# A decoder layer on eight cores: a reordered prologue, six staging buffers for the sample rows, half of the weight casts one tile later, and the sample loads ahead of the next rows

**Trace summary.** One profiled execution on the slowest core, in us unless ns is written; L12 is line 12 of the kernel. 1 busy time (PEld: TensorE's weight loads), 2 busy tenths in 40 slices (PEclk: granted clock), 3 DMA queues, 4 the chain that ended last, 5 costly groups with the idle time before them and its releaser, 6 DMA issues.

```text
span 1988.6 us, 32419 instructions; the slowest of 8 cores (1953.8 to 1988.6 us)
## 1 busy us (share of the span) xinstructions
PE 1492.9 (75%) x10050; PEld 785.9 (40%) x10050; DVE 1032.0 (52%) x1647; ACT 862.5 (43%) x1665; POOL 560.4 (28%) x752
## 2 busy tenths in 40 slices
PE   2569758658756778875868788896778788878886
PEld 1334434324323334443534344443444334435543
DVE  3627446335525677741224677752336677743443
ACT  2436536323313456653412565653334556644321
POOL 3313223131121223430111223443331223434411
PEclk9789889888878899997988899997898889998998
DMA  9477798794333735446797624448773644438855
GB/s 192 76 153 132 122 135 118 139 173 153 126 103 95 149 59 93 91 114 158 171 210 195 150 44 90 84 125 249 210 211 99 138 85 86 107 106 254 245 171 180
DMA packets 129670, 277.79 MB, mean 140 GB/s; under 512 B 14544, under 2 KB 87568, under 8 KB 110288
## 3 DMA queue, kind: packets, MB, share of 16 engines
q0 software_dynamic: 32320, 187.25, 45.5%
q1 hardware_dynamic: 97184, 88.47, 14.7%
HBM read 351.32 MB, written 55.02 MB: 204 GB/s over the span
## 4 chain that ended last, share of the span: by engine, by line
PE 42%; DMA 21%; DVE 13%; issue 11%; ACT 7%; POOL 3%; SPq 2%; DVEq 1%; ACTq 0%; POOLq 0%
PE psb L102 35%; DMA spx<-stg 6%; PE psb L101 4%; PE psb L105 3%; DVE cacc L130 3%; DMA slab<-cv 2%; DMA slab<-wcat 2%; SPq L152 2%; DVE t L120 1%; DMA s_h0n<-sts 1%; DMA slab<-ck 1%; DMA mv_p<-vf 1%; DMA ssm_s<-s_h0n 1%; DVE s_cacc L130 1%; ACT E L117 1%
## 5 line engine op out<-in xcount | busy, mean ns | idle before, releaser
L102 PE MATMUL psb<-hT,slab 128*128 128x512 bf16 x2560 | 608.7, 390 | 18.6 <-DVE CBm L120 12.6
L102 PEld LDWEIGHTS psb<-hT,slab 128*128 128x128 bf16 x2560 | 250.7, 100 | 316.2 <-issue 54.6
L130 DVE SCALAR_TENSOR_TENSOR cacc<-cext,cwT,cacc 128x512 f32<-128x512 f32 x288 | 231.0, 810 | 27.0 <-POOL cext L133 5.1
L120 POOL TENSOR_TENSOR xdd<-xdt,ecd 128x512 bf16<-128x512 bf16 x64 | 69.0, 1079 | 407.1 <-DVE xdt L120 298.3
L102 PE MATMUL psb<-slab,hT 128*128 128x512 bf16 x512 | 133.0, 411 | 39.8 <-DMA slab<-wcat 28.3
L130 DVE SCALAR_TENSOR_TENSOR MT<-E,CBm 128x512 bf16<-128x512 f32 x128 | 103.3, 818 | 109.1 <-ACT E L117 107.6
L117 ACT ACTIVATE gt<-psb 128x512 f32<-128x512 f32 x96 | 56.5, 597 | 202.4 <-PE psb L102 202.2
L102 PE MATMUL psb<-ysT,slab 128*128 128x512 bf16 x512 | 121.9, 397 | 7.3 <-DMA slab<-wb 7.3
L152 POOL DMA_DIRECT2D slab<-wb x70 | 39.5, 565 | 252.4 <-PE psb L102 187.5
L117 ACT ACTIVATE cacc<-psb,cbT,cwT 128x512 f32<-128x512 f32 x96 | 74.9, 780 | 74.9 <-PE psb L102 68.3
L102 PE MATMUL psb<-SelR,lhsE 108*128 108x512 bf16 x136 | 53.6, 394 | 67.2 <-ACT E L117 65.3
(11 more groups left out here) (318 smaller groups left out, 2834.9 us busy)
## 6 DMA issues: line engine op xcount, KB each, us to landing
slab<-wcat POOLq DMA_DIRECT2D x76, 1024.0 KB, 12.4
slab<-wb POOLq DMA_DIRECT2D x70, 1024.0 KB, 7.3
wb<-wcat POOLq DMA_DIRECT2D x16, 1024.0 KB, 14.3
s_h0n<-sts SPq DMA_DIRECT2D x64, 256.0 KB, 5.7
ssm_s<-s_h0n SPq DMA_DIRECT2D x64, 256.0 KB, 5.5
xt<-xp SPq DMA_DIRECT2D x22, 512.0 KB, 7.8
slab<-ck POOLq DMA_DIRECT2D x8, 1024.0 KB, 13.7
slab<-cv POOLq DMA_DIRECT2D x8, 1024.0 KB, 13.6
```

The source lines that it names most:

```text
L102: return self.e.matmul(out, lhsT=lhsT, rhs=rhs, start=start, stop=stop)
L120: return Dry() if self.e is None else self.e.tensor_tensor(out=out, in0=in0, in1=in1, op=op)
L130: return Dry() if self.e is None else self.e.scalar_tensor_tensor(out=out, in0=in0, scalar=scalar, in1=in1, op0=op0, op1=op1)
```

**Old kernel.**

| | us |
|---|---|
| device time, median of 3 runs | 1992.64 (1979.16 to 2078.29) |
| profiled execution, device time | 1990.35 |
| its span on the slowest core (core 1) | 1988.6 |
| spans of the 8 cores | 1953.8 to 1988.6 |
| TensorE / VectorE / ScalarE / GpSimd busy | 1492.9 / 1032.0 / 862.5 / 560.4 |

**Task.**

```python
h = _rmsnorm(x, norm_w)
proj = jnp.einsum('bld,de->ble', h, w_in)
u_pool, z_pool, z_ssd, xbc, dt_raw, q, z_att, gate_logits = jnp.split(proj, _split_points(), axis=-1)
...
y_pool = _pool_mixer(pool_ext, pos0, w_pool_grp, pool_scale) * jax.nn.silu(z_pool)
...
xbc_c = jax.nn.silu(_causal_dwconv(conv_ext, conv_w, conv_b))
...
y_ssm, h_new = _ssd_scan(xs, dt, A, Bm, Cm, h0)
...
y_att = _mem_attention(q, mem_k, mem_v) * jax.nn.silu(z_att)
gates = jax.nn.sigmoid(gate_logits.astype(jnp.float32)).astype(x.dtype).reshape(b, L, N_BRANCH, D_MODEL)
merged = (gates[:, :, 0] * (y_pool @ w_pool_out)
          + gates[:, :, 1] * (y_ssd @ w_ssd_out)
          + gates[:, :, 2] * (y_att @ w_att_out))
x_out = x + merged @ w_out
```

**Modification.**

1. **Constants.** GpSimd builds `lhsE`, `mask_p` and the zeros of `hst` before it waits for the first rows; `SelR` is made by VectorE (`dve_sel`: two small additions and one copy of 128 x 4096 from `ident_f`).
2. **Chunks.** The sample's rows get a buffer of their own (`xs_t`) and are loaded right after the norm's weights, ahead of the seven small parameter loads. The memory chunks' squares, means and roots are issued after the fourth convolution block of seam 0 and their norms and transposes between blocks 4 to 7, not after ride X0.
3. **Staging.** `STG_OF` gives each of the 18 rides one of six places; the copy waits for the last ride of the same place only (or for what lay there before). Keys go through `kf0`, `kf1` and `stgB`, values through `kvf`; waits on their writes are put where the places are used again.
4. **Casts.** Tile 0 casts rows 8 to 15 of `wb` in its even slots; rows 0 to 7 are cast in eight slots of tile 1, and tile 0's merge loads these eight slabs (G00 to G10) from `wcat`.
5. **SyncE's order.** The copy of old pooling rows (`pool_s<-stp`) moves from the prologue to behind the memory outputs. In each merge the sample's first loads stand ahead of the rows: `s_stc(0)` and two `s_xin` in merge 0, four `s_p` in merge 1, all `s_h0n` of the ring and both groups in merges 2 and 3, where the first group follows two `s_h0n` loads and not three.

```diff
@@ build
+    STG = {"A": (stg, "stg_out"), "B": (stg2[1], "stgB_out"), "F": (stgF, "stgF_out"), "C": (xr[0], "stgX_out"), "D": (cacc[2], "stgX_out"), "P": (p32, "stgX_out")}
+    STG_OF = dict(zip(SLABS, "ACAAFBAFBAFBAFADAP"))
+    def ride_out(name):
+        return at(STG[STG_OF[name]][1], name)
@@ load_slabs, cast_slab
-                if key[0] != "M" and SLABS.index(key[0]) >= 18 and key[1] >= 0:
-                    src, row = wb_d, SLABS.index(key[0]) - 18
+                row_ = SLABS.index(key[0]) - 18 if key[0] != "M" else -1
+                if row_ >= 0 and (key[1] or row_ >= 8):
+                    src, row = wb_d, row_
...
-        if row >= 2:
-            e.wait_ge(*at("wb%d_out" % (row % 2), row - 2))
+        order = list(range(8, 16)) + list(range(8))
+        n = order.index(row)
+        if n >= 2:
+            e.wait_ge(*at("wb%d_out" % (order[n - 2] % 2), order[n - 2]))
@@ pool_slot
-        if t == 0:
-            cast_slab(e, s)
+        if t == 0 and s % 2 == 0:
+            cast_slab(e, 8 + s // 2)
+        if t == 1 and s < 12 and s % 3 < 2:
+            cast_slab(e, s // 3 * 2 + s % 3)
@@ dve_sel
+        w = CBm.a(0, [1, 32])
...
+        e.cp(SelR.a(0, [128, 32], [1, 128]), CBm.a(0, [1, 32], [0, 128])).then_inc(*mark("D_hi", "sel", 2))
@@ act_mem
-                    if wi:
+                    if wi == 0:
                         e.wait_ge(*at("xn", "mem", 1))
+                        e.wait_ge(*at("rowsX_out", "X0"))
@@ act_yT
-            e.wait_ge(*at("kv0_out", 1))
-            e.wait_ge(*at("kv1_out", 1))
+            for mc in range(2):
+                e.wait_ge(*at("h%d_out" % mc, "mv"))
...
-                e.wait_ge(*at("stg_out", "AP3"))
+                e.wait_ge(*ride_out("QU3"))
@@ act_q
-        else:
-
-            e.wait_ge(*at("kv1_out", 1))
-            e.wait_ge(*at("kvb", 1, 1, 1))
+            if i8 >= 6:
+                e.wait_ge(*ride_out("X3"))
+        elif i8 >= 2:
+            e.wait_ge(*at("kv1_out", 0))
+            e.wait_ge(*at("kvb", 0, 0, 1))
@@ pe_seam (the other engines' seams alike)
+                if n in (5, 6) and t == 0:
+                    pe_norm(e, "mem", n - 5)
...
             pe_ride(e, "X0")
-            for j in range(2):
-                pe_norm(e, "mem", j)
@@ act_ride
-        if n:
-            e.wait_ge(*at("stg_out", RIDE[n - 1]))
+        place = STG_OF[name]
+        earlier = [x for x in RIDE[:n] if STG_OF[x] == place]
+        if earlier:
+            e.wait_ge(*ride_out(earlier[-1]))
...
-        e.act(stg.a(0), pf[bd.of(*key)].a(0), AF.Silu if name[:2] in ("AP", "ZS") else AF.Copy).then_inc(*free(*key))
+        e.act(STG[place][0].a(0, [1, 512]), pf[bd.of(*key)].a(0), AF.Silu if name[:2] in ("AP", "ZS") else AF.Copy).then_inc(*free(*key))
@@ sp_merge
+        def rows():
+            if t < 3:
+                sp_nextnorm(e, t, 0)
+            sp_out_in(e, t)
```

More of the change, by code:

```diff
@@ L423, in pool_setup @@
         e.asel(gt_p.a(0), gt_p.a(0), [[-1, 128]], ALU.is_gt, 0.0, 0, 1).then_inc(*mark("const", "tri"))
+        e.memset(lhsE.a(0), -1.0).then_inc(*nxt())
+        e.wait_ge(*last())
+        e.asel(lhsE.a(0, [128, 4], [1, 128]), lhsE.a(0, [128, 4], [1, 128]), [[-3, 4], [0, 128]], ALU.is_ge, 0.0, -96, 1).then_inc(*nxt())
+        e.wait_ge(*last())
+        e.asel(lhsE.a(0, [128, 4], [1, 128]), lhsE.a(0, [128, 4], [1, 128]), [[3, 4], [0, 128]], ALU.is_ge, 0.0, 98, -1).then_inc(*nxt())
+        e.wait_ge(*last())
+        e.ts(mask_p.a(0), tri_p.a(0), -1.0, 30000.0, ALU.add, ALU.mult)
+        e.memset(hst.a(0), 0.0)
+        e.memset(hst_b.a(0), 0.0).then_inc(*mark("const", "all"))
         e.wait_ge(*at("xt1_in", 0, 1))
@@ L1286, in act_seam @@
                     act_ride(e, "BC0")
+                    for j in range(2):
+                        act_norm(e, "mem", j)
+                if n in (6, 7) and t == 0:
+                    act_hT(e, "mem", n - 6, mhT, 256)
             if old and (n < 4 if not new else 2 <= n < 6):
@@ L1292, in act_seam @@
             act_ride(e, "X0")
-            for j in range(2):
-                act_norm(e, "mem", j)
-                act_hT(e, "mem", j, mhT, 256)
         for j in range(4):
@@ L1323, in dve_seam @@
                     dve_split(e, t)
+                if n == 3 and t == 0:
+                    for j in range(2):
+                        dve_mean(e, "mem", j)
+                if n in (4, 5) and t == 0:
+                    dve_norm(e, "mem", n - 4, mnw_bc, at("mnw_in"))
             if old and n < 4:
@@ L1332, in dve_seam @@
         if t == 0:
-            for j in range(2):
-                dve_mean(e, "mem", j)
-                dve_norm(e, "mem", j, mnw_bc, at("mnw_in"))
             dve_mem(e)
@@ L1350, in pool_seam @@
                 pool_chead(e, t, n)
+                if n == 4 and t == 0:
+                    for j in range(2):
+                        pool_root(e, "mem", j)
                 if n == 5:
@@ L1360, in pool_seam @@
         next_slab(e, "X0", t)
-        if t == 0:
-            for j in range(2):
-                pool_root(e, "mem", j)
         next_slab(e, "ZS0", t)
@@ L2029, in sp_ride @@
         e.wait_ge(*freed("rf", name))
-        e.dma(spx(name, 0, 512), stg.a(0)).then_inc(*mark("stg_out", name, by=16))
+        src, done = STG[STG_OF[name]]
+        e.dma(spx(name, 0, 512), src.a(0, [1, 512])).then_inc(*mark(done, name, by=16))
         if ride_tm(name):
@@ L3044, in sp_merge @@
             sp_s_conv(e, 1)
+            rows()
             sp_s_stc(e, 1)
@@ L3069, in sp_merge @@
             r = h_ring(o)
-            for n in range(3):
+            for n in range(2):
                 sp_sS_load(e, o + n)
-            for g in range(2):
-                sp_sS_group(e, o // 16 + g)
-            for n in range(3, r):
+            sp_sS_group(e, o // 16)
+            for n in range(2, r):
                 sp_sS_load(e, o + n)
+            sp_sS_group(e, o // 16 + 1)
+            rows()
             sp_sS_yd(e, o // 16)
@@ L3290, in dve_program @@
     def dve_program(e):
+        dve_sel(e)
         for j in range(4):
```

100 lines of the change are left out of this document (58 added, 42 removed).

**Forecast.** It saw TensorE idling on staging writes, GpSimd's selections and loads queued behind rows. Savings of 20 + 50 + 15 - 3 + 9 + 5 + 12 = 108 us from 1990.35 gave 1882, range 1845 to 1925 (own range 1865 to 1900, chance 0.50).

**After the run.** Faster: a run takes 3.9% less time than it did.

The changed kernel takes 1910.3 us (median of 4 runs, 1903.68 to 1916.73) where the kernel before took 1990.59; the ratio is 0.9612, 95% interval 0.9573 to 0.9652, so it is 3.9% faster. The forecast was 1882 with a range of 1845 to 1925: the range holds the time, but of the 108 us of the sum 73.6 came in the profiled executions (spans 1988.6 and 1915.0). The slowest core is now core 3; the spans of the eight cores run from 1861.7 to 1915.0.

The account below looks back on a forecast made before the run.

Parts of the forecast that it names:

- the rival of the rows in the way: Merges: what the rows stood behind becomes late; merge 0 gains 5, merges 1 and 2 nothing; 1906 us, chance 0.20.
- Prologue, 20 forecast: Prologue and seam 0: short VectorE operations, earlier rows and earlier GpSimd constants save 20 us, bounds 13 and 27.
- The sample's rows arrive ahead of ScalarE, which saves its 4.07 of idleness: Prologue: loading the sample's rows earlier ends ScalarE's wait, 4.07 us of the part's 20.
- Tile 0's slots, 50 forecast: Tile 0's slots fall from 279.3 to 229 us, 50 saved, bounds 33 and 61.
- With six places a staging write has two or more rides' time to land: Tile 0's slots: staging waits go, leaving tile 1's pattern plus the rides, 231.9 us, taken as 229.
- The rival of the row buffer: Tile 0's slots: rides sharing one row buffer wait for its small writes, losing 49 of the 50 us; 1931, chance 0.12.
- Merge 0, 15 forecast: Merge 0: 31.5 us of waits less 15.1 for the second load and 1 for f32 slabs; 15 saved, bounds 5 and 25.
- Both waits go: Start of merge 0: ScalarE's 17.63 us for the last staging write and TensorE's 13.91 for the first sample load vanish.
- Tile 1's slots, 3 lost forecast: Tile 1's slots: eight casts ahead of slab loads in GpSimd's queue cost 3 us, bounds 0 and 16.
- the rival of the casts on the path: Tile 1's slots: each of eight casts delays TensorE 14.3 us, 114 instead of 3; 1993 us, chance 0.02.
- Merges 2 and 3, 5 and 12 forecast: Waits for s_cdg behind the rows shrink: merge 2 saves 5 us (bounds 0 and 15), merge 3 saves 12 (5 and 15).
- the variant that I derived with it: Merges: everything left behind the rows is as late as they are; merge 0 gains 10, merge 2 nothing; 98 saved, 1892 us.

Follow-up runs that it names:

- slabs_late: The changed kernel with GpSimd's first three slab loads issued behind the prompt chunks' roots and the landing of the parameter loads; 1903.85 us, ratio 0.9607.
- casts_only: The kernel before with only the halved casts (eight in tile 0, eight in tile 1) and one staging place; 1936.07 us, ratio 0.9758.
- one_place: The changed kernel with all 18 rides through one staging place again; 1906.04 us, ratio 0.9582.
- both_one_place: The kernel of run both with one staging place for all 18 rides; 1895.64 us, ratio 0.9519.
- casts_6_10: The changed kernel with the casts of tile 0's slots 0 and 2 moved to tile 1: six casts and ten; 1886.63 us, ratio 0.9534.
- casts_back: The changed kernel with all 16 casts in tile 0's slots, one per slot, six staging places kept; 1960.67 us, ratio 0.9863.
- both: The changed kernel with the edits of casts_6_10 and slabs_late together; 1888.99 us, ratio 0.9512.
- rows_first: The changed kernel with the row loads at the head of SyncE's queue in all four merges, as before the change; 1926.59 us, ratio 0.9677.
- both_merges: Run both with merge 0's second s_stc load ahead of the rows, and merges 2 and 3's rows behind the fifth state store; 1881.11 us, ratio 0.9460.

**Why the forecast's range held and its reasons did not.**

The time lies in the range of 1845 to 1925, but not in the own range of 1865 to 1900 around 1882: it is 28 us above the forecast and next to the rival of the rows in the way (1906), whose account of merge 0 (5 gained) and merge 2 (nothing) also came in the middle of the cores, though not that of merge 1. That the range held owes much to errors that offset each other, and so to luck.

**Prologue, 20 forecast.** On five cores the first addition came where it was forecast (near 113), with each short operation at its price. The step that failed is "The sample's rows arrive ahead of ScalarE, which saves its 4.07 of idleness": it priced what the moved load gains and not what it was moved past. The parameter loads now stand behind it; `A_bc` was issued at 12.94 us and not at 9.99 (SyncE's eleventh load took 3.34 us to issue before, the eleventh and twelfth 3.37 and 3.25 now, and `A_bc` has become the thirteenth), and on three cores it landed only with the three slab loads issued at 20. On core 3, one of them and the slowest, the part is worth nothing; in the middle of the cores it is worth 23 us. slabs_late shows the race with the slab loads. That the 3 us of later issue let it begin is argued: in before and casts_only, where `A_bc` is issued at 9.8 to 11.6 us and the slab loads at 18 to 21, it landed by 23.9 on all 16 cores, but no run moves these loads back alone.

**Tile 0's slots, 50 forecast, 47.4 measured** (35 in the middle of the cores). The size was right and the cause wrong. The failing step is "With six places a staging write has two or more rides' time to land", with the casts then costed by DMA share as "no bound". casts_only shows that the halved casts alone bring 38 us (266.2 to 227.7); one_place and both_one_place show that the six places bring nothing that these runs can see. Some 13 us more are the first slot's, by the vanished wait for `mv_p<-vf` those of the places of keys and values, though no run undoes them alone; and 16 go again to the wait at the third slot, which the change made itself (230.9 with it, 214.3 in casts_6_10 without). DMA share was the wrong measure: over the cores it is 0.82 to 0.90 in casts_back's slots and 0.79 to 0.84 in those of both, and what a cast costs is the late landing of the small writes beside it. One error covered the other, since both edits stood in one term: the 50 was luck.

**The rival of the row buffer** (0.12) was half right: its wait came once, 17.6 us at X1 on the slowest core, and it is the bound as soon as all casts are back. The forecast read one core, on which this wait was hardly there; five of the other seven had it already, with 8 to 26 us. The Trainium skill (DMA: Bandwidth & Descriptors, Issuing engines are not separate DMA queues) has all queues run on the same 16 engines; the forecast used it against the staging edit and then set it aside by the share of DMA time. By casts_back's 40.46 us for eight small writes the trace agrees with it.

**Merge 0, 15 forecast, 10.0 on the profiled cores and 5 in the middle.** ScalarE's wait went, but TensorE's for `s_stc` only split in two (5.15 + 8.60, the 13.91 of before). The failing step is "Both waits go", with 15.1 us allowed for the second load: the first load in front of the rows still cost 5.15, and over the cores both together cost as much as the one before. By rows_first no gain of the stage is the order's. both_merges shows what was missing: with the second load ahead of the rows too, the merge is 7 to 9 us shorter.

**Tile 1's slots, 3 lost forecast.** They gained 2.2 (1.4 in the middle); ten casts there (casts_6_10) cost nothing either. Slab ZS1's lead was enough, and the rival of the casts on the path is refuted.

**Merge 1, 9 forecast, 12.9 and 6.2**: right, and the order is its cause (7 us by rows_first).

**Merges 2 and 3, 5 and 12 forecast**: -5.5 and 4.5 measured, -1.4 and 5.8 in the middle. In merge 2 the failing step is the term of 5: the reload of the ring waits for a store that took 20.86 us behind the row loads, where I had allowed 15.1, and the saved wait came back whole. Even with that wait cut short the merge gains 1.5 (both_merges), so what bounds it is open. The Trainium skill (DMA: Bandwidth & Descriptors, Queues, rings and completion order) has each ring consumed in its order; the variant that I derived with it, merge 0 at 10 and merge 2 at nothing, 1892 in all, was 10 us nearer than my sum, and the 20.86 agree with it. In merge 3 the sign and the wait were right (15.64 to 5.21), the term twice too large.

Of the marks, the first transposes of `s_stc` came 17 us after the last addition and not within 15; GpSimd's waits for `s_cdg` are under 8, tile 0's slots between 220 and 240 on core 3 and in the middle (212.9 and 214.4 on two cores), tile 1's under 196, as said.

**What to carry to other kernels.**

When several edits act on one stage, price each against the rest of them undone; a sum that fits the stage says nothing of which edit earned it. A bulk copy that is nobody's critical path can still be the bound through the small writes beside it, which the DMA share did not show here: look at how long a small transfer takes to land. A wait that is taken away changes what is in flight further on: here it let a row buffer's writes meet a cast. When a load is moved forward in a queue, ask of each load that it passes what now races with it, and read every core, since the slowest decides.
